# In the spreading stage, the one-hot rows times the gates' low halves: from VectorE to GpSimd, with a second buffer for the rows

## The chip, the cores and the metric

The kernel runs on one core of one Trainium2 chip. The metric is device time in microseconds (us) of one execution. Engines go by the names of the profile: PE is TensorE (PEld its weight loads), DVE is VectorE, ACT is ScalarE, POOL is GpSimd, SP is the queue that issues most transfers; a q behind a name (DVEq) is the engine's instruction queue.

## What is computed

One decoder layer for 1088 tokens: windowed attention and a gated mixer, then a retrieval over 16,384 experts (PEER). Only the second part matters here. Each token has 8 heads with 16 chosen experts each, 128 choices with a gate apiece:

```python
i1 = jnp.take_along_axis(si[:, :, 0], fi // PEER_TOPK, axis=-1)
i2 = jnp.take_along_axis(si[:, :, 1], fi % PEER_TOPK, axis=-1)
e = i1 * N_KEYS + i2
g = jax.nn.softmax(fv, axis=-1)
a = jax.nn.gelu(jnp.einsum('thkd,td->thk', u_tab[e], xb))
return jnp.einsum('thk,thkd->td', (g * a).astype(v_tab.dtype), v_tab[e])
```

## The kernel before

Stages run one behind the other, with a barrier of all engines between them: projection, attention and mixing, finishing (which also ranks the experts), spreading, experts. The change lies in the spreading stage alone.

384 of the tokens fetch their experts' rows one by one in the last stage. For the other 704 every expert is computed, so their gates must stand in a dense table of 128 x 128 gates for each token. The spreading stage builds it. For a token, the 128 choices lie along the partitions; a one-hot row says which i1 a choice has, a one-hot column which i2. The product of the rows, scaled by the gates, with the columns, summed over the choices, is the token's table, one 128x128x128 matmul. To keep the gates' precision in f16, a gate is split into a high half `gh` and a low half `gl`, and the token takes two matmuls into the same sum (L1418 with the high, L1419 with the low half).

The tokens go in 44 batches of 16 (`BT`). For one batch VectorE makes four tiles of 128x2048 f16, in this order: `hot_r` (L1496, the rows by comparing a counting row with `col`), `hot_c` (L1497, the columns likewise), a drain (L1498), `hot_h` (L1499, `hot_r` times `gh`, which counts `hots_ready`) and `hot_l` (L1500, `hot_r` times `gl`, which counts `lows_ready`). `hot_c`, `hot_h` and `hot_l` have two buffers, used in turn; `hot_r` has one. TensorE waits for both counters and does the 32 matmuls of the batch in four groups; ScalarE copies each group to the table in SBUF (L1451), and SP stores four batches at a time.

Between the batches a second job is spread out, 27 steps over the first 38 batches (`gating_after`): for each of 9 blocks of tokens two steps of 24 matmuls with 512 columns (parts 0 and 1, L1394) and one of 12 (part 2, L1403). VectorE's share comes one batch later: in part 1 `pl` (L1478), in part 2 `tg` (L1483, which reads PSUM) and `x1` (L1485, named spread_x in the profile), then the next batch. Before every eighth batch VectorE makes `col`, `gt`, `gh` and `gl` anew (`columns`, L1464 to L1470), five times behind the first. In batch 0 it also makes the low halves of ten weight tiles (L580), each behind a load and a copy of ScalarE; these weights arrive through the tile `piece`, which is of no use after that. GpSimd has no instruction in this stage.

Of the kernel before, what the change touches and what calls it, by code (L numbers as in the profile page):

```python
# [28 lines left out]
F16 = mybir.dt.float16  # L29
U32 = mybir.dt.uint32  # L30
ALU = mybir.AluOpType
# [3 lines left out]
P = 128  # L35
# [11 lines left out]
PH, HALVES, KEYS, TOPK = 8, 2, 128, 16  # L47
# [41 lines left out]
def tokens(n):  # L89

    return slice(STARTS[n], STARTS[n] + (DENSE % P if n == LAST else P))
# [1189 lines left out]
def spread_stage(nc, a, weights, ahead):  # L1281


    BT, QT = 16, 4
    G = BT // QT
    with ExitStack() as stack:
        s = Space(nc, stack, "spread")
# [3 lines left out]
        picks = s.sb("picks", [P, LAST + 1 - GB, 3 * HK])  # L1291
        col = s.sb("col", [P, 2, P, 2], F16)
        gt, gh, gl = s.sb("gt", [P, P]), s.sb("gh", [P, P, 2], F16), s.sb("gl", [P, P, 2], F16)
        hot_r = s.sb("hot_r", [P, BT, KEYS], F16)
        hot_c = s.sb("hot_c", [P, 2, BT, KEYS], F16)
        hot_h, hot_l = s.sb("hot_h", [P, 2, BT, KEYS], F16), s.sb("hot_l", [P, 2, BT, KEYS], F16)
        gbuf = ahead.room[:].rearrange("p (u i t) -> p u i t", u=2, i=KEYS)
# [5 lines left out]
        const_loaded, loaded = s.sem("const_loaded"), s.sems("loaded", 2)  # L1303
        pickT_full, pickT_read = s.sem("pickT_full"), s.sem("pickT_read")
        hots_ready, lows_ready = s.sem("hots_ready"), s.sem("lows_ready")
        g_full, g_read, unit_done = s.sem("g_full"), s.sem("g_read"), s.sem("unit_done")
        g_stored = ahead.g_stored
        p_high, p_ready, x1_scaled = s.sem("p_high"), s.sem("p_ready"), s.sem("x1_scaled")
# [4 lines left out]
        batches = [(n, b) for n in dense for b in range((tokens(n).stop - tokens(n).start) // BT)]  # L1313
# [4 lines left out]
        def gating_after(at):  # L1318

            lo, hi = (min(len(steps), len(steps) * k // (len(batches) - 6)) for k in (at, at + 1))  # L1320
            return steps[lo:hi]

        def spread(values):

            return values.unsqueeze(2).broadcast_to([P, BT, KEYS // 2, 2])

        def by_pair(hot):
            return hot.rearrange("p t (i b) -> p t i b", b=2)

        def halves(t):  # L1330
            return t.rearrange("p (c n) -> p c n", c=2)

        numbers = iota[:].rearrange("p (i b) -> p i b", b=2).unsqueeze(1).broadcast_to([P, BT, KEYS // 2, 2])

        with nc.Block() as block:
# [91 lines left out]
            def _(act):  # L1427
# [3 lines left out]
                def gating(m, part):  # L1431
                    slot = m % 2
                    if part == 0:
                        act.wait_ge(loaded[slot], 64 * (m // 2 + 1))
                        if m > 0:
                            act.wait_ge(pp_full, m)
                        act.activation(ph[:], pt[:, slot], ACT.Copy).then_inc(p_high, 1)
                        act.activation(x1[:, slot], x1[:, slot], ACT.Copy, scale=ALPHA).then_inc(x1_scaled, 1)
                        if m > 0:
                            act.wait_ge(pp_read, m)  # L1440
                    if part < 2:
                        act.wait_ge(gate_full, 2 * m + part + 1)
                        act.activation(tg[:, part * 512:(part + 1) * 512], ps[:, part, :], ACT.Tanh, scale=0.5 / SW).then_inc(gate_read, 1)

                for at, (n, b) in enumerate(batches):
# [9 lines left out]
                    for m, part in gating_after(at):  # L1455
                        gating(m, part)

            @block.vector
            def _(dve):
                def columns(n):  # L1460
                    i = n - GB
                    dve.wait_ge(pickT_full, i + 1)
                    chosen = ps[:, 2, 0:2 * P].rearrange("p (c t) -> p c t", c=2)
                    dve.tensor_copy(col[:], chosen.unsqueeze(3).broadcast_to([P, 2, P, 2]))  # L1464
                    dve.tensor_scalar(gt[:], ps[:, 2, 2 * P:3 * P], SG, None, ALU.mult)
                    dve.drain().then_inc(pickT_read, 1)
                    scaled = gt[:].unsqueeze(2).broadcast_to([P, P, 2])
                    dve.tensor_copy(gh[:], scaled)
                    dve.drain()
                    dve.tensor_tensor(gl[:], scaled, gh[:], ALU.subtract)  # L1470
                    dve.drain()

                def gating(m, part):
                    if part == 1:
                        dve.wait_ge(p_high, m + 1)
                        if m > 0:
                            dve.wait_ge(pp_full, m)
                        dve.tensor_tensor(pl[:], pt[:, m % 2], ph[:], ALU.subtract).then_inc(p_ready, 1)  # L1478
                    if part == 2:
                        dve.wait_ge(gate_read, 2 * m + 2)  # L1480
                        dve.wait_ge(x1_scaled, m + 1)
                        dve.wait_ge(pp_full, m + 1)
                        dve.scalar_tensor_tensor(halves(tg[:]), halves(tg[:]), 1.0, ps[:, 0:2, :], ALU.add, ALU.mult)  # L1483
                        dve.drain()
                        dve.scalar_tensor_tensor(x1[:, m % 2], tg[:], 0.5 / SW, x1[:, m % 2], ALU.mult, ALU.add).then_inc(pp_read, 1)  # L1485
                        dve.drain().then_inc(base_ready, 1)

                dve.wait_ge(const_loaded, 48)
                late = 0
                for at, (n, b) in enumerate(batches):  # L1490
                    if b == 0:
                        columns(n)
                    half, now = at % 2, slice(b * BT, (b + 1) * BT)
                    if at > 1:
                        dve.wait_ge(g_full, (at - 1) * G)
                    dve.tensor_tensor(by_pair(hot_r[:]), numbers, spread(col[:, 0, now]), ALU.is_equal)  # L1496
                    dve.tensor_tensor(by_pair(hot_c[:, half]), numbers, spread(col[:, 1, now]), ALU.is_equal)  # L1497
                    dve.drain()  # L1498
                    dve.tensor_tensor(by_pair(hot_h[:, half]), by_pair(hot_r[:]), spread(gh[:, now]), ALU.mult).then_inc(hots_ready, 1)  # L1499
                    dve.tensor_tensor(by_pair(hot_l[:, half]), by_pair(hot_r[:]), spread(gl[:, now]), ALU.mult).then_inc(lows_ready, 1)  # L1500
                    if at == 0:
                        for j in range(weights.PIECES):
                            weights.split_low(dve, j)
                    elif at > 0:
                        for m, part in gating_after(at - 1):
                            gating(m, part)
                    dve.drain()  # L1507
                for m, part in gating_after(len(batches) - 1):
                    gating(m, part)
# [480 lines left out]
```

## Time and profile before

| | us |
|---|---|
| median of 3 runs | 3520.33 |
| lowest and highest run | 3519.46 and 3525.32 |
| span of the profiled execution, first to last instruction | 3522.2 |
| PE busy in it | 3090.2 (88%) |
| DVE busy | 2451.5 (70%) |
| ACT busy | 817.5 (23%) |
| POOL busy | 1226.4 (35%) |

The spreading stage is about 300 of these 3522 us. The shares above are of the whole span and say nothing of one stage; for that one reads the stretch by itself, the chain of waits (what released each step, followed back from the end) and the instructions in order of time. A group of instructions by line shows busy time, the mean duration of one in ns, and the idle time of its engine just before, with what ended it.

### The profile page before, as it was taken

Reading aid. Unit: us, or ns where it says so; the run is one execution under the profiler, and the core shown is the slowest. Engines: PE = TensorE matmul, PEld = TensorE weight load, DVE = VectorE, ACT = ScalarE, POOL = GpSimd, SP = SyncE. Lnnn points to the kernel's source line nnn. Section 1 sums busy time; section 2 is a strip of 40 time slices with the busy share of each in tenths; the row PEclk is TensorE's granted clock in tenths of the full one; section 3 lists DMA queues with packets and bytes.
Section 4 is the critical chain, followed back from the end, with each engine's and each line's share of the span. In section 5 each row is a group of like instructions: output and inputs, shape, how many; then the busy total and the mean of one; then the engine's idle time right before and its main releaser. Section 6 shows DMA issues by size and latency. Waiting matters only on the chain.

```text
span 3522.2 us, 52918 instructions
## 1 busy us (share of the span) xinstructions
PE 3090.2 (88%) x21424; PEld 2091.5 (59%) x21424; DVE 2451.5 (70%) x4402; ACT 817.5 (23%) x1160; POOL 1226.4 (35%) x867
## 2 busy tenths in 40 slices
PE   5699967389999728865899999999999999999995
PEld 2455556257788615543566666666666666666663
DVE  4111046228988868875888888888888888888875
ACT  3111123212112124431222222222222222222221
POOL 0000000022222000005766656666555555555532
PEclk8899978589999959988999999999999999999997
DMA  6311132547666449989999999999988999899881
GB/s 196 101 58 58 53 124 77 200 167 233 203 208 205 143 148 219 227 200 340 352 321 317 318 317 322 321 319 319 329 320 318 319 324 318 316 319 319 317 277 69
DMA packets 485551, 846.57 MB, mean 240 GB/s; under 512 B 242008, under 2 KB 285312, under 8 KB 481728
## 3 DMA queue, kind: packets, MB, share of 16 engines
q1 hardware_dynamic: 374736, 440.79, 38.1%
q0 software_dynamic: 110592, 402.70, 33.0%
q8 instruction: 153, 2.51, 0.3%
q14 instruction: 70, 0.57, 0.1%
HBM read 751.52 MB, written 93.19 MB: 240 GB/s over the span
## 4 chain that ended last, share of the span: by engine, by line
PE 54%; DVE 3%; DMA 3%; DVEq 2%; POOL 1%; issue 1%; ACT 0%; SPq 0%; POOLq 0%; ACTq 0%
PE experts_ps L1663 26%; PE experts_ps L1650 24%; PE spread_ps L1394 2%; DMA ahead_room<-in_u_rows,experts_place 1%; POOL ahead_room L1735 1%; PE spread_ps L1418 1%; DVE spread_hot_r L1496 1%; DVE spread_hot_h L1499 1%; PE spread_ps L1419 1%; DVEq L1498 1%; DMA scratch_g<-ahead_room 1%; PE spread_ps L1403 1%; DMA experts_yg<-scratch_base 1%; DMA spread_piece<-in_w_merge 0%; DVEq L1507 0%
## 5 line engine op out<-in xcount | busy, mean ns | idle before, releaser
L1650 PE MATMUL experts_ps<-ahead_xh,experts_uh 128*128 128x352 f16 x2048 | 645.3, 315 | 50.4 <-DVE experts_ul L1754 50.4
L1735 POOL DMA_INDIRECT ahead_room<-in_u_rows,experts_place x384 | 562.0, 1464 | 349.9 <-DVE experts_dot L1774 247.4
L1735 POOL DMA_INDIRECT ahead_room<-in_v_rows,experts_place x384 | 505.3, 1316 | 410.1 <-DVE experts_yg L1779 325.2
L1663 PE MATMUL experts_ps<-experts_hh,experts_vh 128*128 128x352 f16 x2048 | 641.3, 313 | 4.8 <-DVE experts_vl L1759 4.8
L1650 PE MATMUL experts_ps<-ahead_xl,experts_uh 128*128 128x352 f16 x2048 | 645.2, 315 | 0.0
L1650 PE MATMUL experts_ps<-ahead_xh,experts_ul 128*128 128x352 f16 x2048 | 644.9, 315 | 0.0
L1663 PE MATMUL experts_ps<-experts_hh,experts_vl 128*128 128x352 f16 x2048 | 641.4, 313 | 0.0
L1663 PE MATMUL experts_ps<-experts_hl,experts_vh 128*128 128x352 f16 x2048 | 641.3, 313 | 0.0
L1774 DVE CUSTOM_DVE_ANT_0 ahead_room<-ahead_room,experts_xg 128x1024 f32<-128x1024 f32 x384 | 450.7, 1221 | 49.4 <-DMA experts_yg<-scratch_base 35.0
L1779 DVE SCALAR_TENSOR_TENSOR experts_yg<-ahead_room,experts_hs,experts_yg 128x1024 f32<-128x1024 f32 x384 | 469.8, 1280 | 0.1
L1707 ACT ACTIVATE experts_act_a<-experts_ps 128x704 f32<-128x704 f32 x128 | 96.8, 756 | 1282.2 <-PE experts_ps L1650 1282.2
L1825 DVE SCALAR_TENSOR_TENSOR experts_hf<-experts_g,experts_act_a 128x704 f32<-128x704 f32 x128 | 114.2, 892 | 279.0 <-ACT experts_act_a L1707 278.8
L1650 PEld LDWEIGHTS experts_ps<-ahead_xh,experts_uh 128*128 128x128 f16 x2048 | 201.5, 98 | 160.2 <-DVE experts_ul L1754 46.9
L939 PE MATMUL finish_ps<-finish_x1t,finish_wq 128*128 128x128 f32 x2304 | 263.2, 275 | 4.6 <-DMA finish_wq<-in_wq 2.5
L1663 PEld LDWEIGHTS experts_ps<-experts_hh,experts_vh 128*128 128x128 f16 x2048 | 200.6, 98 | 110.8 <-DVE experts_vl L1759 5.1
L939 PEld LDWEIGHTS finish_ps<-finish_x1t,finish_wq 128*128 128x128 f32 x2304 | 261.3, 192 | 7.4 <-issue 2.8
L1650 PEld LDWEIGHTS experts_ps<-ahead_xh,experts_ul 128*128 128x128 f16 x2048 | 201.7, 98 | 107.6
L1650 PEld LDWEIGHTS experts_ps<-ahead_xl,experts_uh 128*128 128x128 f16 x2048 | 201.5, 98 | 107.1
L1663 PEld LDWEIGHTS experts_ps<-experts_hl,experts_vh 128*128 128x128 f16 x2048 | 200.6, 98 | 105.6
L1663 PEld LDWEIGHTS experts_ps<-experts_hh,experts_vl 128*128 128x128 f16 x2048 | 200.6, 98 | 105.5
L237 PE MATMUL project_ps<-project_wh,project_xh 128*128 128x512 f16 (+3 forms) x504 | 187.2, 371 | 21.5 <-DVE project_wl L304 21.5
L237 PE MATMUL project_ps<-project_wl,project_xh 128*128 128x512 f16 (+3 forms) x504 | 187.1, 371 | 0.0
(248 smaller groups left out, 4402.6 us busy)
## 6 DMA issues: line engine op xcount, KB each, us to landing
finish_wq<-in_wq SPq DMA_DIRECT2D x36, 2048.0 KB, 9.9
ahead_ut<-in_uT SPq DMA_DIRECT2D x128, 512.0 KB, 8.0
ahead_room<-in_v_slices SPq DMA_DIRECT2D x128, 512.0 KB, 6.7
scratch_g<-ahead_room SPq DMA_DIRECT2D x11, 4096.0 KB
experts_g<-scratch_g SPq DMA_DIRECT2D x128, 352.0 KB, 5.9
scratch_z<-project_z SPq DMA_DIRECT2D x10, 1984.0 KB, 7.1
project_piece<-in_w_in SPq DMA_DIRECT2D x15, 1024.0 KB, 5.6
mix_za<-scratch_z SPq DMA_DIRECT2D x10, 960.0 KB, 5.4
```

Of the source, the lines that this page charges most:

```text
L237: mm = pe.matmul(ps[:r, bank, o:o + c1 - c0], x[:, slot, k, :r], w[:, k, c0:c1], start=k == 0 and j == 0, stop=k == KT - 1 and j == 2)
L939: mm = pe.matmul(ps[:, 4 + j % 2, t * P:(t + 1) * P], wq[:, at % 2, k, t * P:(t + 1) * P], x1t[:, k, :], start=k == 0, stop=k == KT - 1)
L1394: mm = pe.matmul(ps[:, part, :], left[:, slot, k, :], w[:, WPG + k, part * 512:(part + 1) * 512], start=j == 0 and k == 0, stop=j == 2 and ...
L1403: mm = pe.matmul(ps[:, c, :], left[:, k, :], w[:, WPP + k, c * 512:(c + 1) * 512], start=j == 0 and k == 0, stop=j == 2 and k == 1)
L1418: pe.matmul(o, columns_t, hot_h[:, at % 2, now, :], start=True, stop=False)
L1650: mm = pe.matmul(ps[:, 2 * (e % 2) + c, 0:CH], w[:, e % 2, k, :], x[:, k, c * CH:(c + 1) * CH], start=k == 0 and j == 0, stop=k == KT - 1 ...
L1663: mm = pe.matmul(ps[:, 4 + 2 * (w % 2) + c, 0:CH], v[:, w % 2, m, :], h[:, turn % 2, m, c * CH:(c + 1) * CH], start=m == 0 and j == 0, sto ...
L1707: act.activation(chunks(act_a[:, e % 2]), pair(e), ACT.Gelu_apprx_tanh, scale=1.0 / SU).then_inc(a_read, 1)
L1735: pool.indirect_dma_start(fetched[:, slot], None, u_rows if q < HALF else v_rows, bass.IndirectOffsetOnAxis(ap=place[:, b, k:k + 1], axis= ...
L1774: dve.tensor_tensor_reduce(fetched[:, slot], fetched[:, slot], xg[:, b], 1.0, 0.0, ALU.mult, ALU.add, dot[:, b, k:k + 1]).then_inc(fetched ...
L1779: dve.scalar_tensor_tensor(yg[:, b], fetched[:, slot], hs[:, b, k:k + 1], yg[:, b], ALU.mult, ALU.add).then_inc(fetched_used, 1)
L1825: dve.scalar_tensor_tensor(hf[:, e % 2], g[:, e % 2], SH / SG, act_a[:, e % 2], ALU.mult, ALU.mult).then_inc(hf_ready, 1)
```

## The change

VectorE no longer makes `hot_l`. GpSimd makes it, 44 instructions of the same shape and operands, each behind a new counter `rows_ready`, which the drain between `hot_c` and `hot_h` raises. Since the next batch's rows may be made while GpSimd still reads the last ones, the rows get a second buffer, the second half of the weights' tile `piece`. `columns` waits for GpSimd's last product before it overwrites `gh` and `gl`.

```diff
-        hot_r = s.sb("hot_r", [P, BT, KEYS], F16)
+        first_r = s.sb("hot_r", [P, BT, KEYS], F16)
+        other_r = weights.piece[:, 1].rearrange("p j d -> p (j d)").bitcast(F16).rearrange("p (t i) -> p t i", t=BT)
+        hot_r = (first_r[:], other_r)
...
+            @block.gpsimd
+            def _(pool):
+                for at, (n, b) in enumerate(batches):
+                    pool.wait_ge(rows_ready, at + 1)
+                    pool.tensor_tensor(by_pair(hot_l[:, at % 2]), by_pair(hot_r[at % 2]), spread(gl[:, b * BT:(b + 1) * BT]),
+                                       ALU.mult).then_inc(lows_ready, 1)
...
+                    if i > 0:
+                        dve.wait_ge(lows_ready, i * (P // BT))
                     dve.tensor_copy(gh[:], scaled)
...
-                    dve.tensor_tensor(by_pair(hot_r[:]), numbers, spread(col[:, 0, now]), ALU.is_equal)
+                    dve.tensor_tensor(by_pair(hot_r[half]), numbers, spread(col[:, 0, now]), ALU.is_equal)
                     dve.tensor_tensor(by_pair(hot_c[:, half]), numbers, spread(col[:, 1, now]), ALU.is_equal)
-                    dve.drain()
-                    dve.tensor_tensor(by_pair(hot_h[:, half]), by_pair(hot_r[:]), spread(gh[:, now]), ALU.mult).then_inc(hots_ready, 1)
-                    dve.tensor_tensor(by_pair(hot_l[:, half]), by_pair(hot_r[:]), spread(gl[:, now]), ALU.mult).then_inc(lows_ready, 1)
+                    dve.drain().then_inc(rows_ready, 1)
+                    dve.tensor_tensor(by_pair(hot_h[:, half]), by_pair(hot_r[half]), spread(gh[:, now]), ALU.mult).then_inc(hots_ready, 1)
```

VectorE's queue before, from batch 5 to the start of batch 6, with part 2 of a gating block between them:

```order
L1496 TENSOR_TENSOR spread_hot_r<-spread_iota,spread_col 128x2048
L1497 TENSOR_TENSOR spread_hot_c<-spread_iota,spread_col 128x2048
L1499 TENSOR_TENSOR spread_hot_h<-spread_hot_r,spread_gh 128x2048
L1500 TENSOR_TENSOR spread_hot_l<-spread_hot_r,spread_gl 128x2048
L1483 SCALAR_TENSOR_TENSOR spread_tg<-spread_tg,spread_ps 128x1024
L1485 SCALAR_TENSOR_TENSOR spread_x<-spread_tg,spread_x 128x1024
```

The same place after the change (spread_piece is the second buffer of the rows):

```order
L1508 TENSOR_TENSOR spread_piece<-spread_iota,spread_col 128x2048
L1509 TENSOR_TENSOR spread_hot_c<-spread_iota,spread_col 128x2048
L1511 TENSOR_TENSOR spread_hot_h<-spread_piece,spread_gh 128x2048
L1495 SCALAR_TENSOR_TENSOR spread_tg<-spread_tg,spread_ps 128x1024
L1497 SCALAR_TENSOR_TENSOR spread_x<-spread_tg,spread_x 128x1024
L1508 TENSOR_TENSOR spread_hot_r<-spread_iota,spread_col 128x2048
```

One of the four products has gone from the queue; what stood behind it now stands behind `hot_h`. GpSimd's queue before, from the end of the finishing stage into the experts stage (L118 is the barrier between stages):

```order
L1070 TENSOR_TENSOR finish_x<-finish_x,finish_gain 128x1024
L1072 TENSOR_TENSOR finish_x<-finish_x,finish_shift 128x1024
L1082 TENSOR_TENSOR finish_xl<-finish_x1t,finish_xh 128x1024
L820 UNCONDITIONAL_BRANCH
L118 ISA x4
L1724 UNCONDITIONAL_BRANCH
L1726 MEMSET experts_power 128x1
```

And after it, to the first two of the 44 products:

```order
L1082 TENSOR_TENSOR finish_xl<-finish_x1t,finish_xh 128x1024
L820 UNCONDITIONAL_BRANCH
L118 ISA x2
L1461 UNCONDITIONAL_BRANCH
L1465 TENSOR_TENSOR spread_hot_l<-spread_hot_r,spread_gl 128x2048
L1465 TENSOR_TENSOR spread_hot_l<-spread_piece,spread_gl 128x2048
```

GpSimd's queue was empty through the stage and now holds one product for each batch; nothing else on it has moved.

## Rows read from the trace of the kernel before

**Rows 1.** Busy time by engine (count), clock, DMA, GB/s: spreading stage after its weights.
```profile
1297.00:1575.00 278.00, 218.05 (x1928) 147.47 (x1928) 235.91 (x219) 112.84 (x210) 0.00 (x0) 0.89 0.89 217
```

**Rows 2.** Chain that ended last, in order of time (start, us, what): end of the stage.
```profile
1570.78 0.27 PE spread_ps L1418
...
1574.30 0.60 ACT ahead_room L1451
```

**Rows 3.** Instructions in order of time (start, us, what), VectorE: batch 1, a late batch.
```profile
1296.94 1.23 DVE L1496 TENSOR_TENSOR spread_hot_r<-spread_iota,spread_col 128x2048 f16<-128x2048 f16 x1
...
1556.10 1.23 DVE L1496 TENSOR_TENSOR spread_hot_r<-spread_iota,spread_col 128x2048 f16<-128x2048 f16 x1
1557.25 1.22 DVE L1497 TENSOR_TENSOR spread_hot_c<-spread_iota,spread_col 128x2048 f16<-128x2048 f16 x1
1558.54 1.23 DVE L1499 TENSOR_TENSOR spread_hot_h<-spread_hot_r,spread_gh 128x2048 f16<-128x2048 f16 x1
...
1560.99 1.23 DVE L1496 TENSOR_TENSOR spread_hot_r<-spread_iota,spread_col 128x2048 f16<-128x2048 f16 x1
```

**Rows 4.** Groups by line (busy, mean ns, idle before, releaser), VectorE, this stage.
```profile
L1500 DVE TENSOR_TENSOR spread_hot_l<-spread_hot_r,spread_gl 128x2048 f16<-128x2048 f16 x44 | 53.6, 1219 | 0.0
...
L1483 DVE SCALAR_TENSOR_TENSOR spread_tg<-spread_tg,spread_ps 128x1024 f32<-128x1024 f32 x9 | 11.0, 1220 | 18.1 <-PE spread_ps L1403 18.1
```

**Rows 5.** Groups by line, GpSimd, finishing stage.
```profile
L1070 POOL TENSOR_TENSOR finish_x<-finish_x,finish_gain 128x1024 f32<-128x1024 f32 x9 | 21.2, 2357 | 12.2 <-ACT finish_x L997 12.2
...
L1082 POOL TENSOR_TENSOR finish_xl<-finish_x1t,finish_xh 128x1024 f16<-128x1024 f32 x9 | 19.1, 2125 | 67.1 <-ACTq L1004 67.1
...
L1067 POOL TENSOR_TENSOR finish_center<-finish_minus,finish_rstd 128x1 f32<-128x1 f32 x9 | 1.7, 189 | 1.3
```

**Rows 6.** Order of time, VectorE and GpSimd, finishing stage; last, L1204's min/median/max ns.
```profile
822.03 2.29 DVE L1200 TENSOR_TENSOR finish_match<-finish_twice,finish_iota 128x4096 f16<-128x4096 f16 x1
824.40 4.06 DVE L1204 TENSOR_TENSOR finish_match<-finish_match,finish_sif 128x4096 f16<-128x4096 f16 x1
...
822.44 3.88 POOL L1076 TENSOR_TENSOR finish_yl<-finish_yt,finish_yh 128x1024 f16<-128x1024 f32 x1 [12.32 <-ACT finish_yh L988]
...
L1204 DVE TENSOR_TENSOR finish_match<-finish_match,finish_sif x9: 2292/4057/4059, 824.4 to 1244.6; 128x4096 f16<-128x4096 f16 x9
```

**Rows 7.** Order of time, VectorE and GpSimd, end of the experts stage.
```profile
3439.08 2.30 DVE L1797 SCALAR_TENSOR_TENSOR experts_center<-experts_mv,experts_rstd 128x1 f32<-128x1 f32 x1 [0.67 <-POOL experts_rstd L137]
...
3439.03 2.34 POOL L1741 TENSOR_TENSOR experts_yg<-experts_yg,experts_xg 128x1024 f32<-128x1024 f32 x1
...
3489.29 0.16 DVE L1797 SCALAR_TENSOR_TENSOR experts_center<-experts_mv,experts_rstd 128x1 f32<-128x1 f32 x1 [0.66 <-POOL experts_rstd L137]
...
3490.72 1.22 DVE L1793 SCALAR_TENSOR_TENSOR ahead_room<-experts_ps,ahead_room 128x1024 f32<-128x1024 f32 x1
...
3490.88 2.35 POOL L1741 TENSOR_TENSOR ahead_room<-ahead_room,experts_xg 128x1024 f32<-128x1024 f32 x1 [1.62 <-DVE ahead_room L1805]
```

**Rows 8.** Order of time, VectorE: one `columns`, one `pl`, one `x1`.
```profile
1337.82 0.69 DVE L1464 CAST spread_col<-spread_ps 128x512 f16<-128x512 f32 x1
...
1338.83 0.29 DVE L1468 CAST spread_gh<-spread_gt 128x256 f16<-128x256 f32 x1
...
1339.69 1.23 DVE L1496 TENSOR_TENSOR spread_hot_r<-spread_iota,spread_col 128x2048 f16<-128x2048 f16 x1
...
1344.40 0.42 DVE L1478 TENSOR_TENSOR spread_pl<-spread_pt,spread_ph 128x256 f16<-128x256 f32 x1
...
1405.26 1.23 DVE L1485 SCALAR_TENSOR_TENSOR spread_x<-spread_tg,spread_x 128x1024 f32<-128x1024 f32 x1 [0.44 <-issue]
1406.67 1.23 DVE L1496 TENSOR_TENSOR spread_hot_r<-spread_iota,spread_col 128x2048 f16<-128x2048 f16 x1 [0.18 <-issue]
```

**Rows 9.** Order of time, VectorE: first two weight tiles, behind batch 0.
```profile
1269.57 2.35 DVE L580 SCALAR_TENSOR_TENSOR late_w_low<-spread_piece,late_w_high 128x1024 f16<-128x1024 f32 x2
```

**Rows 10.** Order of time, TensorE: eight gating matmuls at the lower clock.
```profile
1305.21 3.18 PE L1394 MATMUL spread_ps<-late_w_high,spread_xh 128*128 128x512 f16 x8
```

More of the change, by code:

```diff
@@ L1305, in spread_stage @@
         hots_ready, lows_ready = s.sem("hots_ready"), s.sem("lows_ready")
+        rows_ready = s.sem("rows_ready")
         g_full, g_read, unit_done = s.sem("g_full"), s.sem("g_read"), s.sem("unit_done")
```

## The prediction

> **What bounds the kernel now.** I read the spreading stage by itself, since the change touches nothing else. First the busy time by engine from batch 1 on [rows 1]: of 278 us VectorE works 236, TensorE 218, GpSimd nothing. Then the chain of waits: in its last batches it goes through VectorE's products, then one batch of matmuls and the last copy to the table [rows 2]. Then the batches in order of time: a late batch, with no gating beside it, starts 4.89 us after the one before (1556.10 to 1560.99, [rows 3]), four VectorE products end to end and no wait. VectorE sets the pace there, TensorE in part of the batches with gating: VectorE waits 18.1 us in all for part 2 of the gating [rows 4]. The experts stage starts behind the last batch, so what the stage gains or loses goes through to the end.
>
> **What GpSimd's product costs alone.** The trace has no GpSimd product of 128x2048 f16. Three GpSimd rows [rows 5]: a product of 1024 elements with f32 operands takes 2357 ns, a difference of 1024 with one f16 operand and f16 result 2125 ns, one element 189 ns. The nearest is the second; per element it is (2125 - 189)/1023 = 1.89 ns, so 2048 elements take 0.19 + 2047 x 1.89 = 4.06 us. That is the value I take. The f32 row gives 4.53 as the upper end. If the 232 ns between the two rows come from the one f16 operand, a second f16 operand saves as much again, and 2048 elements take 3.60: the lower end. That the gates' halves are read with repeated elements has no row on GpSimd; VectorE's products read them so at 1219 ns [rows 4], and I add nothing. [...]
>
> **Whether it runs beside VectorE.** This decides the case, and the trace shows it. In the finishing stage VectorE's L1200, two operands in SBUF, runs from 822.03 to 824.32. GpSimd's difference starts at 822.44 and ends at 826.32, in 3.88 us where such a difference takes 2.12: it ends 2.00 us after VectorE's instruction. VectorE's next, L1204, of the same size as L1200, starts at 824.40 and takes 4.06 us instead of 2.29: it ends 2.14 us after GpSimd's [rows 6]. Each waited for the other to finish; half or more of the nine L1204 show it, by the median. The second place is the experts stage: L1797, one element per partition, takes 2.30 us while a GpSimd addition runs, and 0.16 otherwise; but L1793, with one operand in PSUM, keeps its 1.22 us beside a GpSimd addition [rows 7]. So a GpSimd product and a VectorE instruction with two SBUF operands exclude each other for their whole length. All VectorE products of a batch are of that kind, and so are `pl` and `x1`; `tg` and the first half of `columns` read PSUM.
>
> **The new batch.** VectorE does `hot_r`, `hot_c` and the drain, then starts `hot_h`; GpSimd, released by the drain, finds VectorE at work, waits for `hot_h`, runs; VectorE's next `hot_r` waits for GpSimd. That is one row: 1.15 from `hot_r` to `hot_c`, 1.29 to `hot_h`, 1.23 for it [rows 3]; GpSimd's 4.06 less 0.12, since some of its start lies under the wait (2.12 - 2.00, [rows 6]); and `hot_r` saves 0.15 in the same way (2.29 - 2.14). 1.15 + 1.29 + 1.23 - 0.15 + 4.06 - 0.12 = 7.46 us, against 4.89. VectorE is rid of 1.14 us of queue per batch (1.22 with its end overlapped), and takes 3.9 us of standing still for it.
>
> **The sum from batch 1 to the last copy.** Now: 1296.94 [rows 3] to 1574.90 (the last copy's 1574.30 and its 0.60, [rows 2]), 278.0 us. After:
> - batch 1 up to the end of GpSimd's product, 1.15 + 1.29 + 1.23 + 3.94 = 7.6;
> - 42 further batches at 7.46, 313.3;
> - last matmuls and copy, 1570.68 (end of the last `hot_l`, 0.10 ahead of the first matmul) to 1574.90, 4.2 [rows 2];
> - nine `x1`, from its start to the next `hot_r` 1.41 us each [rows 8], 12.7: they stand outside GpSimd's time. `tg` costs nothing: PSUM, beside GpSimd's 3.94 us;
> - nine `pl` at 0.42 [rows 8], 3.8;
> - five `columns`: the first half lies beside GpSimd's product, but `gh` now waits for it, so 0.86 from `gh` to `hot_r` [rows 8] and about 0.1 to wake, 4.8 in all. Queued behind that wait are `gl` and the next batch, and TensorE waits for those.
>
> Together 346.4, so 68.4 us more. TensorE has room: the last batch, at the lower of its clocks, takes at most 3.5 us (1570.78 to the last copy at 1574.30, [rows 2]), 43 such make 151; with gating at the speed at which it mostly runs now, all its work is the 218 of [rows 1] or little more. VectorE's present waits for part 2 (18.1, [rows 4]) I put at 0, since a batch is 2.6 us longer and each wait is that long at most in the mean (18.1/7); if all stay, 18 more. In batch 0 the first two weight tiles [rows 9] may come behind GpSimd's product, up to 3.9 - 1.1 = 2.8 us later, with loads queued behind them; VectorE's next instruction follows without a drain there, so I put it at 0. If GpSimd goes ahead of `hot_h` rather than behind, the batch has the same four pieces, but `tg` (1.22 and a drain, 1.29) and `col` with `gt` (1.0, 1337.82 to 1338.83, [rows 8]) lose their cover: 9 x 1.29 + 5 x 1.0 = 17 more. SP's and ScalarE's queues hold what they held, and the stores get more time per unit, not less. The second buffer of rows costs nothing: `piece` is free after batch 0.
>
> The profiled span of 3522.2 becomes 3590.6; it stands 1.9 above the median, so the time is **3588.7**.
>
> The rule behind those rows is in the Trainium skill (SBUF — State Buffer, SBUF: two separate sides): GpSimd and VectorE share a port pair, taken for a whole instruction by whichever comes first, and a VectorE instruction with two SBUF inputs needs it against a GpSimd one that reads SBUF. It speaks against this change. By a rule of shared bandwidth the two would stretch each other in part; the two rows with both ends, 3.88 and 4.06, agree with the first.
>
> **The rivals.**
> - *GpSimd's product is slower* than any row, for its repeated operand. Each us is 43 us: at 6 us 3588.7 + 1.94 x 43 = 3672. For it: no row has this operand. Against: VectorE's has no such cost.
> - *TensorE stays at its lower clock*, since it idles longer per batch. At 0.40 us a matmul [rows 10] a part 0 or 1 takes 9.5 us and a part 2 4.8: 43 x 3.5 + 18 x 9.5 + 9 x 4.8 = 365, and with the first product and the last copy some 373, 95 over now: 3615. Against: the mean granted clock is 0.89 now [rows 1], and a gating step after such a slow start ran faster within itself.
> - *The product takes half as long*, two f16 elements per read: 2.1 us, and excluded still. The batch is 5.5 us, the sum 263; with the waits of now (18 for part 2 and some more) it comes to within 15 us of 278 either way: 3520.
> - *The two don't exclude each other* for f16 tiles, at 4.06. VectorE's batch falls to 3.75 and GpSimd's 4.17 sets the pace, 0.72 better; but the low halves come 4.2 us after `hot_c` where now it is 2.4. The 31 batches in which VectorE waits for nobody gain 22, the 12 or so behind a wait for TensorE lose 1.8 each, 22: no change, 3520.
> - *Faster*: no exclusion, and a short product. Where it takes under 2.3 us, the low halves come no later than now and every VectorE-bound batch gains its 1.14: 35 at most, some 23 after TensorE's waits: 3497. Against it stand [rows 5] and [rows 6] both.
>
> **How the numbers follow.** Forecast 0.72 (exclusion, product 3.6 to 4.53, either order); slower product 0.10; lower clock 0.04; half as long 0.05; no exclusion, no change 0.05; faster 0.04. The forecast's own ends are 0.46 x 43 = 20 below and above, with 17 for the order above: 3569 to 3626. To hold 8 in 10 the range goes to 3562 below (a product of 3.45) and 3632 above, which takes in the clock and the near part of a slower product. A difference of 0.2%, 7 us, is about what can be told from none. Slower: 0.72 + 0.10 + 0.04 = 0.86; same 0.05 + 0.05 = 0.10; faster 0.04.
>
> **What would show it.** In the profile after, GpSimd's product should show about 5.1 us (4.06 and a wait for `hot_h`) and `hot_r` about 5 us instead of 1.23, both at once; the late batches should lie 7.5 us apart, and the stage should grow by 68 with the stages before and behind it unchanged. A `hot_r` of 1.23 beside a running GpSimd product breaks the main step; a long `hot_h` with a short `hot_r` says GpSimd went first; batches at 7.5 but a stage that grew otherwise point to the waits for TensorE that I put at 0.

## The result and the profile after

The changed kernel takes 3600.2 us (median of 4 runs, 3597.78 to 3604.29), the kernel before 3520.32 on the same chip (3519.46 to 3525.32): 1.0225 times as long [1.0213, 1.0238], 80 us more. The profiled executions differ by 75.2 us (spans 3597.4 and 3522.2); the rest is where each of the two stands among its kernel's runs. Slower was forecast, at 3588.7 within 3562 to 3632.

First the busy times of the spreading stage from batch 1 on: us from and to, length, then PE, PEld, DVE, ACT and POOL, the granted clock, the DMA share and GB/s.

```profile
1297.00:1650.00 353.00, 233.47 (x1928) 156.24 (x1928) 335.80 (x177) 117.63 (x213) 155.11 (x43) 0.85 0.70 173
```

Against [rows 1] VectorE has 42 instructions fewer (177 for 219) and is busy 100 us longer. The groups by line show where that time sits, and what ends the idle time before a group:

```profile
L1511 DVE TENSOR_TENSOR spread_hot_h<-spread_hot_r,spread_gh 128x2048 f16<-128x2048 f16 x22 | 102.9, 4677 | 2.6
...
L1465 POOL TENSOR_TENSOR spread_hot_l<-spread_hot_r,spread_gl 128x2048 f16<-128x2048 f16 x22 | 79.4, 3607 | 183.1 <-DVEq L1510 183.1
...
L1421 PE MATMUL spread_ps<-spread_hot_h,spread_hot_c 128*128 128x128 f16 x704 | 109.3, 254 | 146.4 <-DVE spread_hot_h L1511 146.4
...
L1495 DVE SCALAR_TENSOR_TENSOR spread_tg<-spread_tg,spread_ps 128x1024 f32<-128x1024 f32 x9 | 10.9, 1208 | 0.0
```

The same view of the kernel before, for `hot_h` and `hot_r`:

```profile
L1499 DVE TENSOR_TENSOR spread_hot_h<-spread_hot_r,spread_gh 128x2048 f16<-128x2048 f16 x44 | 53.9, 1226 | 3.3
L1496 DVE TENSOR_TENSOR spread_hot_r<-spread_iota,spread_col 128x2048 f16<-128x2048 f16 x44 | 53.9, 1225 | 14.2 <-PE spread_ps L1419 9.2 <-issue 2.5
```

`hot_h`, 1226 ns before, lasts 4677 ns (half of the 44 have the buffer `spread_piece` as their input and take 4661). GpSimd's product takes 3607 ns. TensorE waits for `hot_h`, 146 us in all. VectorE's waits for TensorE, 18.1 us at `tg` [rows 4] and 9.2 ahead of `hot_r`, are gone.

The instructions in order of time show who waits for whom. VectorE (start, duration, what), batches 1 and 2:

```profile
1299.21 1.23 DVE L1508 TENSOR_TENSOR spread_piece<-spread_iota,spread_col 128x2048 f16<-128x2048 f16 x1
1300.36 1.22 DVE L1509 TENSOR_TENSOR spread_hot_c<-spread_iota,spread_col 128x2048 f16<-128x2048 f16 x1
1301.69 4.67 DVE L1511 TENSOR_TENSOR spread_hot_h<-spread_piece,spread_gh 128x2048 f16<-128x2048 f16 x1
1306.46 1.22 DVE L1508 TENSOR_TENSOR spread_hot_r<-spread_iota,spread_col 128x2048 f16<-128x2048 f16 x1
...
1308.94 4.68 DVE L1511 TENSOR_TENSOR spread_hot_h<-spread_hot_r,spread_gh 128x2048 f16<-128x2048 f16 x1
```

GpSimd in the same two batches, with its idle time and what ended it in brackets:

```profile
1301.68 3.61 POOL L1465 TENSOR_TENSOR spread_hot_l<-spread_piece,spread_gl 128x2048 f16<-128x2048 f16 x1 [31.25 <-DVEq L1510]
1308.93 3.61 POOL L1465 TENSOR_TENSOR spread_hot_l<-spread_hot_r,spread_gl 128x2048 f16<-128x2048 f16 x1 [3.64 <-DVEq L1510]
```

The drain (L1510) releases both. GpSimd starts 0.01 us ahead and runs at its own pace to 1312.54. `hot_h` starts at 1308.94 and ends 1.08 us after GpSimd, at 1313.62. It stands still for 3.45 us, and the profile books that as busy time, inside its duration. Then `hot_r` takes its usual 1.22. A plain batch lasts 1306.46 - 1299.21 = 7.25 us, against 4.89 in [rows 3].

A step of the gating costs its full length now. VectorE at the first part 2:

```profile
1331.03 4.68 DVE L1511 TENSOR_TENSOR spread_hot_h<-spread_piece,spread_gh 128x2048 f16<-128x2048 f16 x1
1335.63 1.21 DVE L1495 SCALAR_TENSOR_TENSOR spread_tg<-spread_tg,spread_ps 128x1024 f32<-128x1024 f32 x1
1336.91 1.23 DVE L1497 SCALAR_TENSOR_TENSOR spread_x<-spread_tg,spread_x 128x1024 f32<-128x1024 f32 x1
1338.32 1.23 DVE L1508 TENSOR_TENSOR spread_hot_r<-spread_iota,spread_col 128x2048 f16<-128x2048 f16 x1 [0.18 <-issue]
```

`tg` and `x1` together move the next batch back by 2.52 us beyond the plain 7.25. Read in the same way, each of the five `columns` costs 1.87 us (1352.82 to 1354.69) and each `pl` 0.34. From batch 1's first product to that of the last batch, at 1638.76, this makes 42 x 7.25 + 9 x 2.52 + 5 x 1.87 + 9 x 0.34 = 339.6, and the trace shows 339.55. Batch 1 itself starts late, behind the weight tiles of batch 0:

```profile
1266.84 4.68 DVE L1511 TENSOR_TENSOR spread_hot_h<-spread_hot_r,spread_gh 128x2048 f16<-128x2048 f16 x1
1271.44 2.35 DVE L580 SCALAR_TENSOR_TENSOR late_w_low<-spread_piece,late_w_high 128x1024 f16<-128x1024 f32 x2
```

The first two tiles come at 1271.44, in [rows 9] at 1269.57, and batch 1 at 1299.21, in [rows 3] at 1296.94: 2.3 us later, though batch 0 began 0.5 us sooner than before. From there to the end of the last copy (1649.91) there are 350.7 us, against 278.0: 72.7 more. With the 2.3 of batch 0 that is 75.0 of the 75.2 us between the spans. So the whole loss lies in this stage.

### The profile page after: what moved, and what is told of

It reads as the page before. It is cut to its first block, busy times and chain, and to the rows that moved or that the text cites. A ratio compares the mean times of both kernels' runs of the same rounds, so it can differ in the third digit from the quotient of the medians.

```text
span 3597.4 us, 52918 instructions
## 1 busy us (share of the span) xinstructions
PE 3104.2 (86%) x21424; PEld 2098.3 (58%) x21424; DVE 2551.9 (71%) x4358; ACT 820.1 (23%) x1160; POOL 1383.1 (38%) x911
## 4 chain that ended last, share of the span: by engine, by line
PE 49%; DVE 7%; DVEq 3%; DMA 3%; POOL 1%; issue 1%; ACT 0%; SPq 0%; POOLq 0%; ACTq 0%
PE experts_ps L1674 26%; PE experts_ps L1661 24%; DVE spread_hot_h L1511 4%; DVEq L1510 1%; DVEq L1518 1%; DMA ahead_room<-in_u_rows,experts_place 1%; POOL ahead_room L1746 1%; DVE spread_hot_r L1508 1%; DVE spread_piece L1508 1%; DMA scratch_g<-ahead_room 1%; DVEq L1496 1%; DMA experts_yg<-scratch_base 0%; DMA spread_piece<-in_w_merge 0%; DVE spread_x L1497 0%; DVEq L1806 0%
## 5 line engine op out<-in xcount | busy, mean ns | idle before, releaser
L1421 PE MATMUL spread_ps<-spread_hot_h,spread_hot_c 128*128 128x128 f16 x704 | 109.3, 254 | 146.4 <-DVE spread_hot_h L1511 146.4
```

Source lines behind the costliest of these rows:

```text
L1421: pe.matmul(o, columns_t, hot_h[:, at % 2, now, :], start=True, stop=False)
```

## The experiments

The theory, from the forecast: a GpSimd product that reads SBUF and a VectorE product with two operands in SBUF exclude each other for their full length. VectorE therefore pays about 3.5 us of standing still to be rid of a product worth 1.1 us. The rivals are some other cost of the change (the second buffer, the new waits, GpSimd's accesses as such), or mere lateness of the low halves for TensorE. Each run is compared with the kernel before on its own chip, where that takes 3515.22 us (the extra product, the two kernels with PSUM operands, GpSimd behind `hot_h`) or 3521.27 us (the others); ratios and differences are against these.

### The second buffer alone

The kernel before, with two buffers for the rows; `hot_l` stays on VectorE.

```diff
-        hot_r = s.sb("hot_r", [P, BT, KEYS], F16)
...
+        hot_r = (first_r[:], other_r)
...
-                    dve.tensor_tensor(by_pair(hot_r[:]), numbers, spread(col[:, 0, now]), ALU.is_equal)
+                    dve.tensor_tensor(by_pair(hot_r[half]), numbers, spread(col[:, 0, now]), ALU.is_equal)
...
```

> The kernel before with the second buffer for the rows alone; the four products stay on VectorE. Theory: the buffer costs and gives nothing, since VectorE itself reads the rows and works in order: within 5 us of the kernel before. Rival (part of the loss is the buffer, by its place in SBUF): 10 us or more above it.

3519.93 us, 0.9993 [0.9983, 1.0003] of the kernel before. A plain batch takes 4.89 us and `tg` waits 18.1 us for TensorE, both as in [rows 3, 4]:

```profile
L1485 DVE SCALAR_TENSOR_TENSOR spread_tg<-spread_tg,spread_ps 128x1024 f32<-128x1024 f32 x9 | 11.0, 1219 | 18.1 <-PE spread_ps L1405 18.1
```

The buffer costs nothing, and gives nothing while VectorE makes all four products.

### A GpSimd product that nobody waits for

The kernel before, with a GpSimd product of the same shape, from fixed tiles into the tile `piece`, once in each batch from batch 1 on. It is released by the same drain, and no engine waits for it.

```diff
...
+                for at in range(1, len(batches)):
+                    pool.drain()
+                    pool.wait_ge(rows_ready, at + 1)
+                    pool.tensor_tensor(by_pair(spare), by_pair(fixed), spread(other), ALU.mult)
...
-                    dve.drain()
+                    dve.drain().then_inc(rows_ready, 1)
```

> The kernel before, with hot_l on VectorE as it was; from batch 1 on GpSimd makes in addition a product of the same shape and types from tiles that do not change, into a tile that nobody reads; no engine waits for it. Theory (exclusion): each of the 43 batches has one VectorE instruction 3.4 to 3.6 us longer, 43 x 3.5 = 150 less what VectorE's present waits for TensorE (27 us) take up: 3640 to 3670. Rival (the changed kernel is slow only because TensorE now waits for a slower product): nobody waits here, so 3520.

3643.39 us, 1.036 [1.0342, 1.0377]: 128 us more, for work that nothing depends on. The groups by line:

```profile
L1510 DVE TENSOR_TENSOR spread_hot_h<-spread_hot_r,spread_gh 128x2048 f16<-128x2048 f16 x44 | 202.3, 4599 | 5.2
...
L1467 POOL TENSOR_TENSOR spread_piece<-late_w_high,spread_iota 128x2048 f16<-128x2048 f16 x43 | 155.1, 3607 | 354.4 <-DVEq L1509 354.4
```

`hot_h` goes from 1226 to 4599 ns in the mean, though it shares no tile with GpSimd's product and nothing on VectorE waits for GpSimd: 44 x 3.37 = 148. VectorE's waits for TensorE, 27.3 us in the kernel before (18.1 at `tg`, 9.2 at `hot_r`), fall to 0.2 in return, which leaves 121. From the first `hot_r` to the last copy the stage is 122.6 us longer (432.7 against 310.0); where the other 5 of the 128 us lie is not shown. Neither a data dependence nor late low halves can make this; the two engines exclude each other.

### GpSimd that only writes

The same place, but two memsets of 128x2048 f16 in each batch in place of the product: GpSimd is busy as long, and reads nothing.

```diff
...
+                    pool.wait_ge(rows_ready, at + 1)
+                    for _ in range(2):
+                        pool.memset(spare, 0.0)
+                        pool.drain()
...
```

> The kernel before, with hot_l on VectorE; from batch 1 on GpSimd sets a spare tile of 128x2048 f16 to zero twice per batch, which reads nothing from SBUF; by the long memset of the trace (7936 f32 in 6.7 us) some 1.7 us each, 3.4 per batch, as long as the product. Theory A (VectorE is held up only by GpSimd instructions that read SBUF): 3515 to 3520, the time of the kernel before. Theory B (by any that use SBUF): hot_h, hot_l or the next hot_r wait up to 3.4 us per batch, 3600 to 3650.

3523.9 us, 1.0006 [0.9996, 1.0016]: no difference that can be told from none, with a plain batch of 4.93 us for 4.89. First the groups by line, then batch 1 in order of time:

```profile
L1466 POOL MEMSET spread_piece<- 128x2048 f16 x86 | 155.2, 1804 | 236.0 <-DVEq L1509 230.7 <-issue 0.4
...
L1510 DVE TENSOR_TENSOR spread_hot_h<-spread_hot_r,spread_gh 128x2048 f16<-128x2048 f16 x44 | 53.9, 1225 | 5.2
```

```profile
1300.44 3.73 POOL L1466 MEMSET spread_piece<- 128x2048 f16 x2 [118.58 <-DVEq L1509]
...
1300.47 1.23 DVE L1510 TENSOR_TENSOR spread_hot_h<-spread_hot_r,spread_gh 128x2048 f16<-128x2048 f16 x1
1301.61 1.22 DVE L1511 TENSOR_TENSOR spread_hot_l<-spread_hot_r,spread_gl 128x2048 f16<-128x2048 f16 x1
```

155 us of GpSimd in either kernel, 128 us of loss in one and none in the other. `hot_h` and `hot_l` run at full speed inside the memsets. So a GpSimd that is busy and only writes excludes nothing; its product, which also reads, does. A GpSimd instruction that reads only one tile was not run. The Trainium skill (SBUF — State Buffer, SBUF: two separate sides) says that an instruction with two SBUF inputs on VectorE contends only against a GpSimd instruction that reads SBUF; these two runs agree, 4599 against 1225 ns.

### One VectorE operand in PSUM

If a second operand in SBUF is the condition on VectorE's side, then products with one operand in PSUM should run beside GpSimd, and there the same move should pay. In both of the next kernels `col` and the high halves are kept in PSUM as f32, so that `hot_r`, `hot_c` and `hot_h` have one operand there. The first is the changed kernel so treated, the second the kernel before.

```diff
...
+        kept = s.psum("kept", [P, 512])
+        col = kept[:, 0:2 * P].rearrange("p (c t) -> p c t", c=2)
+        gh_kept = kept[:, 2 * P:3 * P]
...
-                    dve.tensor_tensor(by_pair(hot_h[:, half]), by_pair(hot_r[half]), spread(gh[:, now]), ALU.mult).then_inc(hots_ready, 1)
+                    dve.tensor_tensor(hot_h[:, half], hot_r[half], over_keys(gh_kept[:, now]), ALU.mult).then_inc(hots_ready, 1)
...
```

> The changed kernel, but hot_r, hot_c and hot_h take their second operand (col, and the gates' high halves) from PSUM in f32 instead of from SBUF in f16; GpSimd's product is as in the changed kernel. Theory (exclusion only between instructions that both have two SBUF operands): hot_h is not held up beside GpSimd; the three VectorE products take some 2.2 us each in f32, a batch 6.7 us, so the same move that loses 80 us with SBUF operands gains here against the twin with hot_l on VectorE: 40 to 60 us under it. Rival (GpSimd holds up VectorE whatever it reads): hot_h 5 us or more, a batch 10.2, 90 us or more above the twin.

> The twin: the kernel before, with hot_l on VectorE, and the second operands of hot_r, hot_c and hot_h in PSUM in f32. Both theories: three products at 2.2 us and hot_l at 1.14, a batch 7.9 us; 43 x 3.0 = 129 over the kernel before, less up to 27 of present waits: 3620 to 3650.

With `hot_l` on GpSimd 3603.02 us (1.025 [1.0229, 1.027] of the kernel before), with `hot_l` on VectorE 3630.43 (1.0328 [1.0307, 1.0348]). Here the move **gains** 27 us. Groups by line, on GpSimd first:

```profile
L1517 DVE TENSOR_TENSOR spread_hot_h<-spread_hot_r,spread_kept 128x2048 f16<-128x2048 f16 x22 | 50.3, 2287 | 2.6
...
L1470 POOL TENSOR_TENSOR spread_hot_l<-spread_hot_r,spread_gl 128x2048 f16<-128x2048 f16 x22 | 79.4, 3607 | 187.5 <-DVEq L1516 187.5
...
L1496 DVE TENSOR_TENSOR spread_pl<-spread_pt,spread_ph 128x256 f16<-128x256 f32 x9 | 15.1, 1674 | 0.0
```

And on VectorE:

```profile
L1505 DVE TENSOR_TENSOR spread_hot_h<-spread_hot_r,spread_kept 128x2048 f16<-128x2048 f16 x44 | 100.7, 2288 | 3.3
...
L1506 DVE TENSOR_TENSOR spread_hot_l<-spread_hot_r,spread_gl 128x2048 f16<-128x2048 f16 x44 | 53.6, 1218 | 0.0
...
L1484 DVE TENSOR_TENSOR spread_pl<-spread_pt,spread_ph 128x256 f16<-128x256 f32 x9 | 3.8, 418 | 0.0
```

`hot_h` takes 2287 ns beside GpSimd and 2288 without it: no exclusion. These kernels change the place of the operand and its type together, but the type alone does not do it: `pl`, with an f32 operand and both operands in SBUF, is held up beside the same product, 1674 ns against 418. The plain batch falls from 8.07 to 6.98 us, by the 1.09 that a product leaves. Of the 43 x 1.09 = 47 us 27 arrive. What takes the rest is in the trace: `pl` costs 9 x 1.26 = 11.3; `columns` waits 3.2 for GpSimd, and `tg` 3.0 for TensorE; batch 0 is 1.1 longer (35.90 against 34.78 to batch 1) in place of its gain of 1.09. The expected gain was right in sign and too large in size. An f32 operand in PSUM is no way out, though: it costs 1.06 us in each of three products, and both kernels are over 80 us slower than the one before.

### Half of GpSimd's product

The changed kernel, with GpSimd's product over 8 of a batch's 16 tokens; the low halves of the other 8 are left out.

```diff
-                    pool.tensor_tensor(by_pair(hot_l[:, at % 2]), by_pair(hot_r[at % 2]), spread(gl[:, b * BT:(b + 1) * BT]),
-                                       ALU.mult).then_inc(lows_ready, 1)
+                    few = slice(b * BT, b * BT + BT // 2)
+                    pool.tensor_tensor(by_pair(hot_l[:, at % 2, 0:BT // 2]), by_pair(hot_r[at % 2][:, 0:BT // 2]),
+                                       spread(gl[:, few])[:, 0:BT // 2], ALU.mult).then_inc(lows_ready, 1)
...
```

> The changed kernel with GpSimd's product over 8 of a batch's 16 tokens; the low halves of the other 8 are left at zero, so this much is left out of the table. Theory (VectorE stands still for the whole length of the product): by the one-element row of 0.19 us and the 3.61 measured, the product takes 1.9 us, hot_h 2.97 instead of 4.68, a plain batch 5.5 instead of 7.25; 44 x 1.71 = 75 us less, of which waits for TensorE give back 10 to 25: 3535 to 3550. Rival (the hand-over between the two engines costs, not the product's length): within 15 us of the changed kernel's 3600.

3537.55 us, 1.0041 [1.0025, 1.0057]. Groups by line:

```profile
L1514 DVE TENSOR_TENSOR spread_hot_h<-spread_piece,spread_gh 128x2048 f16<-128x2048 f16 x22 | 65.3, 2966 | 2.6
...
L1466 POOL TENSOR_TENSOR spread_hot_l<-spread_piece,spread_gl 128x1024 f16<-128x1024 f16 x22 | 41.7, 1896 | 130.7 <-DVEq L1513 130.7
...
L1496 DVE SCALAR_TENSOR_TENSOR spread_tg<-spread_tg,spread_ps 128x1024 f32<-128x1024 f32 x9 | 11.0, 1218 | 11.5 <-PE spread_ps L1406 11.5
```

GpSimd's product falls by 1.711 us, `hot_h` by 1.711 (4.677 to 2.966), the plain batch by 1.71 (to 5.54): one for one. Even at half the work and half the low halves the move loses, since 1.90 us of exclusion are more than 1.14 us of product. This run also prices the rival of a product half as long: it was to end where the kernel before does, and ends some 16 us higher, at 1.90 us a product. `tg` waits for TensorE again, 11.5 us.

### GpSimd behind `hot_h`

In the forecast GpSimd went behind `hot_h`, so that `tg` and the first half of `columns`, which read PSUM, lay beside its product. In the changed kernel it goes ahead. Here it is made to go behind: it waits for `hots_ready`, and the drain counts nothing.

```diff
-                    pool.wait_ge(rows_ready, at + 1)
+                    pool.wait_ge(hots_ready, at + 1)
...
-                    dve.drain().then_inc(rows_ready, 1)
+                    dve.drain()
```

> GpSimd's product is released by hot_h instead of by the drain in front of it; nothing else differs from the changed kernel. Theory: the two engines exclude each other, and whoever is released first goes first; the changed kernel pays for the order only where VectorE work that reads PSUM (tg, the first half of columns) lost its cover, and in batch 0. Then hot_h is back at 1.23 us, the batch keeps its four pieces (7.0 to 7.25 us between plain batches), and the time falls by 9 x 1.1 + 5 x 0.9 + 2.8 = 17 us, by 27 if the batch is 7.0: 3573 to 3583. Rival: the order makes no difference, 3600.

3584.81 us, 1.0195 [1.0178, 1.0212] of the kernel before, against 1.0225 for the change: some 10 us better, where 17 to 27 were expected. VectorE in order of time, at the first part 2:

```profile
1320.74 1.22 DVE L1510 TENSOR_TENSOR spread_hot_h<-spread_hot_r,spread_gh 128x2048 f16<-128x2048 f16 x1
1322.05 4.67 DVE L1507 TENSOR_TENSOR spread_piece<-spread_iota,spread_col 128x2048 f16<-128x2048 f16 x1
...
1327.94 1.22 DVE L1510 TENSOR_TENSOR spread_hot_h<-spread_piece,spread_gh 128x2048 f16<-128x2048 f16 x1
1333.08 1.22 DVE L1494 SCALAR_TENSOR_TENSOR spread_tg<-spread_tg,spread_ps 128x1024 f32<-128x1024 f32 x1 [3.92 <-PE spread_ps L1405]
```

GpSimd in the batch ahead of it, then `tg`'s group by line:

```profile
1322.04 3.61 POOL L1464 TENSOR_TENSOR spread_hot_l<-spread_hot_r,spread_gl 128x2048 f16<-128x2048 f16 x1 [3.59 <-DVE spread_hot_h L1510]
```

```profile
L1494 DVE SCALAR_TENSOR_TENSOR spread_tg<-spread_tg,spread_ps 128x1024 f32<-128x1024 f32 x9 | 11.0, 1222 | 27.5 <-PE spread_ps L1405 27.5
```

This is the batch of the forecast: a short `hot_h`, then the next batch's rows stand still behind GpSimd. The plain batch is 7.20 us. The gains by place, each the spacing of `hot_h` here against that in the changed kernel:

| place | changed kernel, us | GpSimd behind, us | together |
|---|---|---|---|
| batch 0 to batch 1 | 34.85 | 32.10 | -2.75 |
| five batches with `columns` | 9.12 | 8.25 | -4.4 |
| nine batches with `pl` | 7.59 | 7.34 in the mean | -2.2 |
| nine batches with `tg` and `x1` | 9.77 | 9.46 in the mean (8.61 to 10.47) | -2.8 |
| nineteen plain batches | 7.25 | 7.20 | -0.8 |

Together 12.9 us; the last batch gives 0.5 of it back (its low halves come behind `hot_h`), another 1.8 are lost behind the stage, and the spans differ by 10.8. The first row shows the term of batch 0: the weight tiles are late by 2.8 us because GpSimd goes ahead, and without that the spacing is that of the kernel before (32.08). The fourth row is the miss. `tg` is free to run beside GpSimd, but has nothing to read: the low halves come 3.6 us after `hot_h`, TensorE does that batch first and the gating behind it, and VectorE's waits for part 2, 18.1 us in the kernel before and 0 in the changed one, are 27.5. Of the 9 x 1.29 = 11.6 us of cover that the forecast gave `tg` only 2.8 are to be had.

### Low halves on ScalarE instead

ScalarE is busy for 113 of the stage's 278 us [rows 1]. Here the kernel before gets the second buffer, and ScalarE makes the low halves of 6 of 16 tokens, one scaled copy each, between its copies of the batch before; VectorE makes the other 10.

```diff
...
+                def few_lows(at):
+                    act.wait_ge(rows_ready, at + 1)
+                    b = batches[at][1]
+                    for t in range(AT, BT):
+                        done = act.activation(hot_l[:, at % 2, t, :], hot_r[at % 2][:, t, :], ACT.Copy,
+                                              scale=low_scale[:, b * BT + t:b * BT + t + 1])
+                    done.then_inc(few_ready, 1)
...
```

> The kernel before with the second buffer, and the low halves of 6 of a batch's 16 tokens made on ScalarE (one instruction per token, the gate's low half as its scale), in the middle of its copies; VectorE makes the other 10. ScalarE is busy 113 of the stage's 278 us. Theory (what failed is the pairing of GpSimd with VectorE, not the wish to relieve VectorE): hot_l falls by 0.43 us, 31 VectorE-bound batches gain 13, five columns lose 0.3 each, TensorE's waits take part of it: 5 to 12 us under the kernel before. Rival (ScalarE's copies come later and hold up TensorE): 5 us or more above it.

3521.12 us, 0.9997 [0.9987, 1.0006]: no gain, where 5 to 12 us were expected. Groups by line:

```profile
L1520 DVE TENSOR_TENSOR spread_hot_l<-spread_piece,spread_gl 128x1280 f16<-128x1280 f16 x22 | 18.0, 818 | 0.0
...
L1455 ACT ACTIVATE spread_hot_l<-spread_hot_r,spread_low_scale 128x128 f16<-128x128 f16 x132 | 40.9, 394 | 22.4 <-DVEq L1518 22.4
...
L1503 DVE SCALAR_TENSOR_TENSOR spread_tg<-spread_tg,spread_ps 128x1024 f32<-128x1024 f32 x9 | 11.0, 1221 | 30.6 <-PE spread_ps L1408 30.6
...
L1424 PE MATMUL spread_ps<-spread_hot_h,spread_hot_c 128*128 128x128 f16 x704 | 96.2, 236 | 85.0 <-ACT spread_hot_l L1455 47.6 <-DVE spread_hot_l L1520 37.4
```

`hot_l` falls from 1219 to 818 ns and the plain batch from 4.89 to 4.53, with nothing lengthened on VectorE. But `tg`'s waits for part 2 rise from 18.1 to 30.6: VectorE gets to `tg` sooner, and TensorE does not finish sooner. By the spacing of `hot_h`, the plain batches together gain 6.8 us and those with `pl` 5.3, and the nine with `tg` lose 9.0. TensorE's last wait ahead of a batch is for ScalarE's low halves in 47.6 of 85.0 us, but it was idle there for 85.1 before. How much of the lost gain is TensorE's own work in the gating batches and how much the later low halves, this run does not tell apart.

The gain is not all gone inside the stage, though. From the first `hot_r` to the last copy the stage takes 305.5 us in the profiled execution, against 310.0 in the kernel with the second buffer alone. From the last copy to the end it takes 1952.0 against 1946.9. ScalarE's first ten copies of the experts stage (`experts_uh`), here and in the kernel with the buffer alone:

```profile
L1703 ACT ACTIVATE experts_uh<-ahead_ut 128x1024 f16<-128x1024 f32 x10 | 10.5, 1055 | 83.9 <-DMA ahead_ut<-in_uT 79.3 <-PEq L119 4.6
```

```profile
L1685 ACT ACTIVATE experts_uh<-ahead_ut 128x1024 f16<-128x1024 f32 x10 | 10.5, 1055 | 77.0 <-DMA ahead_ut<-in_uT 74.2 <-PEq L119 2.8
```

They wait 1.8 us longer at the barrier and 5.1 longer for loads. So in this execution the next stage took back what this one had gained. Why the loads come no sooner is not shown, nor that other executions lose as much there: the profiled one is the slowest of ten.

## Why the forecast was right, and where its terms were off

**The main step held.** That a GpSimd product and a VectorE product with two SBUF operands exclude each other was read from two places in other stages [rows 6, 7], and each side of that condition has now been shown in this one: a product that nobody waits for costs 128 us, memsets of the same length nothing, and a PSUM operand on VectorE lifts it. The conclusion, that VectorE pays more in standing still than it is spared, holds down to a product of half the size.

**The sum came out near for partly wrong reasons.** The terms, from batch 1 to the last copy:

| term | forecast, us | measured, us | difference |
|---|---|---|---|
| 42 batches | 42 x 7.46 = 313.3 | 42 x 7.25 = 304.5 | -8.8 |
| nine `tg` and `x1` | 12.7 | 9 x 2.52 = 22.7 | +10.0 |
| five `columns` | 4.8 | 5 x 1.87 = 9.35 | +4.55 |
| nine `pl` | 3.8 | 9 x 0.34 = 3.1 | -0.7 |
| batch of the end, to the last copy | 7.6 + 4.2 = 11.8 | 1638.76 to 1649.91 = 11.15 | -0.65 |
| together | 346.4 | 350.7 | +4.4 |
| batch 0 | 0 | 2.3 | +2.3 |

- *GpSimd's product* was taken at 4.06 us and is 3.607. I chose the row with one f16 operand; the lower end, 3.60, which let a second f16 operand save as much as the first, is the time measured. By 0.45 x 43 this term alone was some 19 us too long. An element costs 2.12 ns with f32 operands (2357 - 189 over 1023), 1.89 with one in f16 [rows 5], and 1.67 with both (3607 - 189 over 2047); the halved product gives 1.67 too (3607 - 1896 over 1024). The Trainium skill (GPSIMD Engine Reference, 3.1 Elementwise — side-by-side cycle accounting) puts the f32 cost down to two inputs that take turns at a read port. No run here shows that cause; the rows show that the price falls with f16, to 3.61 us for 2048 elements where the f32 rows would give 4.53.
- *The order* was wrong: GpSimd goes first, by 0.01 us in 43 of the 44 batches and by 0.36 in one. The forecast had GpSimd, released by VectorE's own drain, find VectorE already at work on `hot_h`. It named the other order and priced it at up to 17 us; it costs 10.0 + 4.55 = 14.6. The sign that it gave for this, a long `hot_h` with a short `hot_r`, is what the trace shows; the 5.1 us of GpSimd and the 5 us of `hot_r` did not come. But its price compared the order with a state that does not exist: with GpSimd behind `hot_h` most of `tg`'s cover goes to a wait for TensorE.
- *The hand-over.* With a product of 3.61 the forecast's batch would be 7.01; it is 7.25. GpSimd's start is not hidden under a wait, since it does not wait (0.12), from `hot_c` to `hot_h` it is 1.33 to 1.34 us where it was 1.29, and `hot_r` follows 0.09 behind the end of `hot_h`. 42 x 0.24 = 10 us.
- *Batch 0* was put at 0 with an upper end of 2.8. It is 2.3, or 2.8 from the start of its `columns`. The reasoning was that VectorE's next instruction follows `hot_h` without a drain; with GpSimd in front of `hot_h` that is no help.
- *Waits for part 2* were put at 0, and are 0. The 9.2 us ahead of `hot_r`, which the sum did not name, are gone too.
- *TensorE's clock* fell as the rival of the lower clock had it, from 0.89 to 0.85 in the stage, but from batch 1 on VectorE nowhere waits for TensorE. That rival's 3615 did not come.
- *That the stage's loss goes through to the end* held: from the last copy to the end it is 1947.3 us before and 1947.5 after. For a gain it need not hold: in the profiled execution with ScalarE's help the next stage took back the 4.5 us.

So the product alone would have put the forecast some 19 us too high, and the order, the hand-over and batch 0 some 27 too low (14.6, 10 and 2.3 us). With `pl` and the end that leaves the 6.8 us by which the span differs from the forecast's 3590.6 (3597.4). The other 4.7 to the median lie in the two profiled executions: that of before stood 1.9 above its median in span, that of after stands 2.8 below.

## What to carry to other kernels

Before work is moved from VectorE to GpSimd, ask of both what they read: if GpSimd's instruction reads SBUF, as these products with two tiles did, and VectorE's neighbours have two operands there, the move costs VectorE GpSimd's whole duration and spares it its own. By that sum it pays only where GpSimd is the faster. An instruction that is suddenly longer at unchanged shape can be a wait in disguise; compare durations by shape before reading idle times. And where an engine is spared work in front of a step that waits for another engine or for a transfer, look first at whether that is ready sooner: with ScalarE's help VectorE's plain batch was 0.36 us shorter, the stage of the profiled execution only 4.5, and the kernel not at all.

## What the runs showed of the hardware

- A GpSimd product of two f16 tiles takes 1.67 ns per element (3607 - 189 over 2047), 21% less than one of f32 tiles (2.12).
- Of two instructions that the same drain releases, GpSimd's was first in every batch of the changed kernel, by 0.01 us in 43 of 44, and VectorE's, one place behind the drain on its own queue, stood still.
- GpSimd memsets of 1804 ns leave VectorE's products of two SBUF operands at 1225 ns; beside a GpSimd product of two SBUF operands, `hot_h` takes 4599 to 4677.
- A VectorE product of 128x2048 f16 takes 1226 ns with both operands in SBUF, 2288 with one as f32 in PSUM, and 2287 with GpSimd beside it.
